# Hymba-style encoder block on eight cores: order of the weight and row transfers between mixing and MLP

### What is the reference?

```
# token mixing: attention (window 128) and gated spatial mixing, one output projection
z = rmsnorm(h, g_mix) @ w_in
h = h + concat(rmsnorm(attn), rmsnorm(sgu)) @ w_out
# gated MLP
c = rmsnorm(h, g_ffn)
gate, val = split(c @ w_up)                 # 2816 columns each
gate = dwconv3_centred(gate)                # tokens t-1, t, t+1
h = h + (gelu(gate) * val) @ w_down
# per-layer embedding
h = h + (p @ w_ple_proj) * sigmoid(rmsnorm(h, g_ple) @ w_ple_gate)
return rmsnorm(h, g_final)
```

### Which lines change?

On POOL the issue of w_down part 1 moves ahead of the norm of block 31's mixing output and of both LOAD_UP(5), and no longer waits for the transposes of blocks 0 to 3. On SP the store of block 31 goes ahead of LOAD_A(4), and a new job HOLD(1), which only waits until part 1 of w_down has landed, stands between LOAD_A(4) and LOAD_A(5); so LOAD_A(5), LOAD_R(0) and LOAD_R(1) are issued after that. LOAD_GFIN moves from there to window 1. In `feeding`, window 0, NORM_A(4) and NORM_A(5) move from chunks 14 and 18 to 15 and 20, LOAD_WG from 16 to 19, and LOAD_R and LOAD_PT from 10 to 20.

```diff
@@ LAST @@
     "POOL": [...
-            ("NORM_A", 2), ("NORM_SGU", 30), ("NORM_A", 3), ("NORM_SGU", 31), ("LOAD_UP", 5, 0), ("NORM_ATT", 31), ("LOAD_UP", 5, 1), ("LOAD_DN", 1),
+            ("NORM_A", 2), ("NORM_SGU", 30), ("NORM_A", 3), ("LOAD_DN", 1), ("NORM_SGU", 31), ("LOAD_UP", 5, 0), ("NORM_ATT", 31), ("LOAD_UP", 5, 1),
             ("LOAD_DN", 0), ("LOAD_DN", 2)],
...
-            ("STORE_H", 28), ("TURN", 1), ("TURN", 2), ("TURN", 3), ("STORE_H", 29), ("STORE_H", 30), ("LOAD_A", 4), ("STORE_H", 31), ("LOAD_A", 5),
-            ("LOAD_GFIN",)],
+            ("STORE_H", 28), ("TURN", 1), ("TURN", 2), ("TURN", 3), ("STORE_H", 29), ("STORE_H", 30), ("STORE_H", 31), ("LOAD_A", 4), ("HOLD", 1),
+            ("LOAD_A", 5)],
@@ feeding @@
-            if ci == (10 if w == 0 else 4):
+            if ci == (20 if w == 0 else 4):
                 put("LOAD_R", 2 * w)
                 put("LOAD_R", 2 * w + 1)
                 put("LOAD_PT", w)
...
-            if ci in ((6, 12) if w > 0 else (14, 18)) and w + 2 < NW:
-                put("NORM_A", 2 * (w + 2) + (ci in (12, 18)))
-            if w == 0 and ci == 16:
+            if ci in ((6, 12) if w > 0 else (15, 20)) and w + 2 < NW:
+                put("NORM_A", 2 * (w + 2) + (ci in (12, 20)))
+            if w == 0 and ci == 19:
                 put("LOAD_WG")
+            if w == 1 and ci == 6:
+                put("LOAD_GFIN")
@@ gpsimd_program, LOAD_DN @@
-                    for b in range(4):
-                        c_ready(q, b)
+                    if job[1] != 1:
+                        for b in range(4):
+                            c_ready(q, b)
@@ sync_program @@
+                elif name == "HOLD":
+                    q.wait_ge(dn_in[job[1]], 16)
```

### Where does the old version spend its time?

One profiled execution on the slowest core, in us unless ns is written; L12 is line 12 of the kernel. 1 busy time (PEld: TensorE's weight loads), 2 busy tenths in 40 slices (PEclk: granted clock), 3 DMA queues, 4 the chain that ended last, 5 costly groups with the idle time before them and its releaser, 6 DMA issues.

```text
span 1566.9 us, 32642 instructions; the slowest of 8 cores (1551.3 to 1567.2 us)
## 1 busy us (share of the span) xinstructions
PE 1469.6 (94%) x10817; PEld 979.1 (62%) x10920; DVE 903.1 (58%) x1740; ACT 710.8 (45%) x1303; POOL 446.2 (28%) x814
## 2 busy tenths in 40 slices
PE   4899999999894699999999999999999999999996
PEld 3545555555473376675867768576675867758572
DVE  3766676766663175564745647465564745647464
ACT  3655765767632143352634425254352634425242
POOL 5545778877621011110111101011110111100101
PEclk9899999999997799999999999999999999999998
DMA  9549989997499914033231312223032230312122
GB/s 186 100 98 182 165 179 176 166 176 143 116 178 160 114 18 105 14 99 62 59 91 22 105 43 70 61 59 105 15 99 61 59 101 19 99 35 52 33 47 68
DMA packets 144661, 146.35 MB, mean 93 GB/s; under 512 B 103376, under 2 KB 117872, under 8 KB 143856
## 3 DMA queue, kind: packets, MB, share of 16 engines
q1 hardware_dynamic: 122496, 106.73, 27.6%
q0 software_dynamic: 22000, 37.54, 17.1%
HBM read 120.43 MB, written 33.55 MB: 98 GB/s over the span
## 4 chain that ended last, share of the span: by engine, by line
PE 69%; issue 8%; DVE 8%; POOL 6%; ACT 3%; DMA 3%; another core or an unknown queue 2%; DVEq 0%; POOLq 0%; ACTq 0%; SPq 0%
PE ps L660 20%; PE ps L651 15%; PE ps L647 15%; PE ps L669 7%; PE ps L630 3%; PE ps L596 3%; PE ps L556 2%; DVE t L938 2%; DVE hR L968 1%; DVE sg L965 1%; DMA wq<-w_q 1%; DMA x<-x 1%; ACT sg L780 1%; POOL upv L1094 1%
## 5 line engine op out<-in xcount | busy, mean ns | idle before, releaser
L647 PE MATMUL ps<-cT,upg 128*128 128x258 bf16 x2816 | 374.2, 274 | 2.6 <-DVE upv L820 2.6
L651 PE MATMUL ps<-cT,upv 128*128 128x256 bf16 x2816 | 364.6, 272 | 3.0 <-DVE uT L953 3.0
L660 PE MATMUL ps<-dn,uT 128*128 128x512 bf16 x1376 | 309.0, 383 | 32.0 <-DMA dn<-w_down 30.4
L758 ACT ACTIVATE t<-ps,convp 128x256 f32<-128x256 f32 x352 | 196.2, 561 | 244.3 <-PE ps L647 235.5
L647 PEld LDWEIGHTS ps<-cT,upg 128*128 128x128 bf16 x2816 | 275.0, 98 | 46.2 <-issue 2.8
L651 PEld LDWEIGHTS ps<-cT,upv 128*128 128x128 bf16 x2816 | 272.9, 97 | 42.3 <-issue 6.6
L987 POOL TENSOR_SCALAR ss<-ss 128x1 f32<-128x1 f32 (+1 forms) x112 | 21.8, 195 | 951.3 <-ACT db L771 398.6
L660 PEld LDWEIGHTS ps<-dn,uT 128*128 128x128 bf16 x1408 | 138.7, 99 | 196.4 <-issue 36.5
L938 DVE SCALAR_TENSOR_TENSOR t<-ps,convp,t 128x256 f32<-128x256 f32 x352 | 169.6, 482 | 104.1 <-ACT t L758 103.1
L940 DVE SCALAR_TENSOR_TENSOR t<-ps,convp,t 128x256 f32<-128x256 f32 x352 | 170.3, 484 | 38.0 <-DVE t L938 1.4
L765 ACT ACTIVATE ge<-t 128x256 bf16<-128x256 f32 x352 | 144.1, 409 | 58.3 <-DVE t L940 55.3
(11 more groups left out here) (116 smaller groups left out, 1500.5 us busy)
## 6 DMA issues: line engine op xcount, KB each, us to landing
hmid<-x SPq DMA_DIRECT2D x32, 512.0 KB, 6.9
hA<-hmid SPq DMA_DIRECT2D x32, 512.0 KB, 4.4
hR<-hmid SPq DMA_DIRECT2D x32, 512.0 KB, 4.6
out<-hR SPq DMA_DIRECT2D x32, 512.0 KB, 2.9
x<-x SPq DMA_DIRECT2D x26, 512.0 KB, 8.1
xT<-xT POOLq DMA_DIRECT2D x12, 512.0 KB, 8.7
upg<-w_up POOLq DMA_DIRECT2D x4, 1024.0 KB, 13.6
upv<-w_up POOLq DMA_DIRECT2D x4, 1024.0 KB, 14.3
```

The source lines that it names most:

```text
L647: mm = pe.matmul(ps(b)[:, 0:PW + 2], up[gi, 0][:, k, o:o + 128], cT[:, k, LH - 1:LH + PW + 1], start=k == 0, stop=k == 7)
L651: mm = pe.matmul(ps(b + 1)[:, 0:PW], up[gi, 1][:, k, o:o + 128], cT[:, k, LH:LH + PW], start=k == 0, stop=k == 7)
L660: mm = pe.matmul(ps(b), uT[:, ci, ts], dn_row(ci)[:, half * 512:half * 512 + 512], start=ci == 0, stop=ci == NFC - 1)
L758: act.activation(t1_r[c % 2], ps(bank[job])[:, 1:PW + 1], AF.Identity, scale=convp[:, ci, 1:2], bias=convp[:, ci, 3:4]).then_inc(tap_mid)
```

### How fast was the old version?

| | us |
|---|---|
| median of 3 runs | 1562.93 |
| lowest, highest | 1562.28, 1695.72 |
| the profiled execution's own time | 1569.41 |
| its span, slowest core (core 0) | 1567.2 |
| its spans, other cores | 1551.3 to 1566.9 |

### What was expected?

The start of U(1, 0) on the slowest core was taken as the bound: 534.0 + 1026.2 = 1560.2 us span, -7.0, profiled 1562.4. With runs' median 6.5 below the profiled execution, 1556 was forecast, range 1550 to 1561.

### What happened to the run time?

| | before | after |
|---|---|---|
| median of 12 runs each, us | 1568.21 | 1558.85 |
| lowest, highest | 1561.72, 1814.25 | 1555.70, 1692.92 |
| profiled execution | 1569.41 | 1555.70 |
| its slowest core | core 0, 1567.2 | core 2, 1553.8 |

The account below looks back on a forecast made before the run.

Parts of the forecast that it names:

- What bounds the kernel: The start of U(1, 0) on the slowest core decides; the rest of the span stays constant at 1026 to 1028 us.
- Part 1 earlier: On POOL, w_down part 1 is issued at 435.2 and lands at 463.4 us instead of 485.9.
- Turn 3 beside it: Turn 3, issued as part 1 is, was counted as 0 delay; upper end 20 us more to land.
- `upv` and U(0, 19): `upv` lands at 483.3 us, so U(0, 19) starts at 489.5 instead of 480.1; bounds 0 and 12 us.
- Part 0 and part 2: w_down part 0 lands at 491.6, ending the 9.17 us wait; part 2 at 505 to 515, second wait 6 to 16.
- The final gain, 3 us: Its 512 KB load leaves the backlog ahead of the weights, which at 170 GB/s shortens it by 3 us.
- What is late next is turn 4: Before U(1, 0), turn 4 lands between 530 and 540 us, taken as 533.5, so U(1, 0) starts at 534.
- The sum: Whole span 534.0 + 1026.2 = 1560.2 us against 1567.2, so -7.0: 5.5 from the shorter backlog, the rest the tail.
- Rival 1: The transfer was hidden anyway: U(1, 0) stays within 3 us of 541; 1560 to 1566 us, chance 0.20.
- Rival 2: Turn 4 lands in 24 us and part 2 without a tail: U(1, 0) at 523, 1545 us, chance 0.14.
- Rival 3: Late `upv` moves turn 4 into the stretch of `wg`; it lands at 540 to 549, up to 1571 us, chance 0.14.
- Rival 4: Part 1 is issued early but the DMA engines start it no sooner; only 3 us gained, 1560 us, chance 0.04.

Follow-up runs that it names:

- a_no_hold: The changed kernel without HOLD in SP's list, so LOAD_A 5 and LOAD_R 0 and 1 leave right behind LOAD_A 4; ratio to before 0.9974, undisturbed 0.9959.
- a_gfin_back: The changed kernel with the load of the final gain put back behind LOAD_A(5); ratio to the kernel before 0.9985, undisturbed 0.9981.
- b_dn_first: The kernel before with only w_down part 1 issued first and without the wait for the transposes; 1562.05 us, ratio 1.0001.
- a_dn_back: The changed kernel with w_down part 1 issued at its old place, HOLD and all other moves kept; 1564.26 us, ratio to before 1.0004.
- a_pt_back: The changed kernel with only the load of p for window 0 back at chunk 10, ahead of wg; ratio to before 0.9990, undisturbed 0.9980.
- b_wg_pieces: The kernel before with wg loaded by eight DMAs of 256 KB with 2 KB rows, nothing else changed; ratio 0.9913, undisturbed 0.9929.
- a_wg_pieces: The changed kernel with wg loaded by eight DMAs of 256 KB; ratio to before 0.9881, undisturbed 0.990; median of all 1572.5 us against 1564.0 before.
- a_wg_after_turns: The changed kernel with the issue of wg and wp held on POOL until turns 4 and 5 landed; 1570.55 us over 4 runs, ratio to before 1.0053.

### Why was the prediction right, and where it was wrong?

**What bounds the kernel: right.** Nearly everything between the cores and between the kernels lies ahead of U(1, 0); the rest of the span is 1025.5 to 1025.6 us, against 1026 to 1028 forecast. The exception is a pair of cores at a low clock, which the profile of before did not show.

**Part 1 earlier: right.** Landing at 464.0, forecast 463.4; core by core it lands 25.0 to 28.9 us after its issue, forecast 28.2. The 18 us of first come, first served are not met on any core. The Trainium skill (DMA: Bandwidth & Descriptors, Queues, rings and completion order) says that an engine goes round the queues that have work, and the trace agrees with that. The cores without HOLD lie at 456 to 464, so HOLD did nothing for it. That HOLD costs nothing was wrong, though it does not show on the slowest core (`a_no_hold`).

**Turn 3 beside it: nearly.** 0 was counted. Turn 3 took 7.8 to 9.5 us to land instead of 3.4 to 4.4, and POOL's issue of part 0 waited 1.2 to 2.8 us for it, but TensorE did not.

**`upv` and U(0, 19): right in kind, too large.** `upv` was to land at 483.3 and landed at 480.7; U(0, 19) started at 487.0 instead of 489.5. But that sets core 2 against a forecast for core 0, and core 2 ran some 4 us behind core 0 before the change too. The wait for `upv` is 6.2 to 8.7 us where it was 2.5 to 2.6, so it grew by 3.6 to 6.1 us and not by 9.4.

**Part 0 and part 2: right.** Part 0 at 488.5 (491.6), part 2 at 510.4 (505 to 515), the first wait gone, the second at 13.5 us on the slowest core (6 to 16), 4.9 to 14.0 over all.

**The final gain, 3 us: not contradicted.** The profile of `a_gfin_back` points its way by 3.3 us, the times by 1.6.

**"What is late next is turn 4": wrong.** This is the step that failed. I let turn 4 land at 530 to 540 and U(1, 0) wait for it at 534 on the slowest core, with more cores waiting at the halo copy than before. It landed at 515.2 to 525.5 and no core waited. Part 2's last share stayed the bound, and U(1, 0) stands at 510.4 + 17.9 = 528.3 on the slowest core. The term behind it is the end of the backlog. The forecast let it end 5.5 us earlier, `wp` at 535 instead of 540.8, and it ended 18 us earlier, at 522.5, as the slow stretch became shorter. Turn 4 follows `wp` by 1.4 to 3.0 us on every core, as the forecast's own alternative (with `wp` at the latest) had it. What shortened the stretch is open in part: the latest `wp` of any core is 530.6 in `b_dn_first`, 529.3 in `a_dn_back`, 531.6 in `a_pt_back`, 525.8 in `a_gfin_back` and 521.3 in `a_no_hold`, so several of the moves have a share in it. Two of them were counted as nothing: `wg`, issued at 474 to 480 us where it was 471 to 475, which no run tested alone; and the load of p, which wasn't priced at all. With the load of p ahead of `wg`, turn 4 does land at up to 532.2 in `a_pt_back`, almost as forecast.

**The sum.** 1560.2 us of span were forecast and 1553.8 measured, so -7.0 against -13.4 between the two profiled executions. Nearly all of the 6.4 us of difference is that of U(1, 0), 534.0 against 528.3. By the ratio it is -7.5 us, and -5 against the undisturbed executions of later sessions. That 1556 came so near to the 1558.85 measured is in part luck. The profiled execution of before lay 6.5 us above the median shown and that of after 3 below its own, so the profiles show about twice the gain of the times or more. The forecast was some 6 us too small for the profiles, the profiles are some 6 to 8 us too large for the times, and the two cancel.

**The rivals.** Rival 1 (it was hidden anyway) is excluded: U(1, 0) starts 12.7 us earlier on the slowest core, and the ratio's interval lies below 1. Rival 2 had the right condition, part 2 with turn 4 in time, and the wrong size, since the tail of part 2 stayed. Rival 3 did not happen with this change. Rival 4 is excluded by the landing of part 1.

**The cause beneath.** Most of the long wait for part 2 in the kernel before, and all the waits at the halo copy, come from `wg` as one transfer beside the turns and w_down's last shares. Shown: in pieces, with the order otherwise untouched, the ratio is 0.9913, and 0.9929 undisturbed; its interval overlaps that of the change. The throughput of the stretch doubles, no core waits for the halo copy, and the wait for part 2 falls from 22.7 to 8.5 us. The wait before the down projection stays at 7.0 us. With holding `wg` back it is the second edit to `wg` alone that takes 17 us from the last start of U(1, 0). Argued only: that it is the length of the rows. Eight transfers in place of one differ in number too, and the last of them is issued 6.5 to 12.6 us after the first in `b_wg_pieces` (3.8 in `a_wg_pieces`); no run here changed one of these alone. By the Trainium skill (DMA: Bandwidth & Descriptors, Queues, rings and completion order) an engine drains a whole packet from one queue before it turns to the next. A 16 KB packet of `wg` would then hold up each small packet of a turn; no run here shows this by itself, and it does not explain why fewer bytes move in the stretch.

### What carries over to other kernels?

When two transfers are late together, look at what travels beside both before moving either: here an edit to a third transfer's form, out of sight in the waits, was worth at least as much as a reordering of both. Two conditions of nearly one size must be eased together, or an experiment on each alone will say that it is worth nothing. And every DMA that a change moves gets a price and a look at what stands behind it in the queue, the smallest too. Where the slowest core alone is measured, the mean over the cores tells what an edit costs or gains on the rest.

### What did the runs show of the hardware that was not expected?

- **Busier and slower.** The share of the DMA engines was 1.17 at 111 GB/s and 1.36 at 84 GB/s with `wg` in one piece beside the turns, 1.11 to 1.20 at 184 to 219 GB/s in eight pieces. The share alone doesn't say what is moved.
- **Last shares.** The last of the 16 shares of part 2 landed 11 us after the median one on the slowest core, 4.4 to 12.9 us on the others, and 1.5 to 19.0 us in the kernel before.
- **An issue that waits for a landing.** The issue of part 2 on POOL sat for 17.39 us (10.94 in the earlier trace rows) and went at 464.3, when part 1 had landed at 464.0. On all eight cores it went 0.3 us after part 1, the first of the large transfers in a row. Before the change it was `upg` that stood first, and on seven of eight cores the issue went 0.3 to 0.4 us after its landing. So part 2 is issued 10 us later than before on the cores compared, and still lands 12 us earlier.
- **A pair of neighbouring cores at a clock of 0.81**, which costs 13 to 25 us after U(1, 0). In the three executions profiled with it the stretch is 162 us long on each of these cores, shorter stretches at half speed within it included: from 442 to 604 us in two of them, from 507.5 to 669.5 us in the third. It comes to nearly every kernel here, the one before too: in 1 of 25 and 13 of 25 of its executions in two sessions on one chip and in 9 of 31 on another (both pairs of a die in two and one of these). The changed kernel had it in none of 12. Whether it comes more often where TensorE waits less, as the runs of `a_wg_after_turns` suggest, these counts don't settle, and its cause stays open. For the versions with `wg` in pieces this means that their gain of 0.7 to 1% is that of an execution without it, and that `a_wg_pieces`, which had it in five of ten, was slower by the median of all.
